# The mLSTM decode chunk in the middle of the prompt chunks, its state updates spread over two later steps, on one Trainium2 core

## The chip, the cores and the metric

The kernel runs on one core of a Trainium2 chip. The metric is device time in microseconds (us) from one call to its end. Three runs of the kernel before took 2697.43, 2702.18 and 2701.71 us; the median is 2701.71.

## What is computed

One layer of a decoder: a normed and modulated input goes through one wide projection, whose columns feed two groups of heads, retention and mLSTM. Their outputs are joined and go through the output projection, a residual, and a gated MLP with a short convolution. There are 2048 prompt tokens (16 chunks of 128) and 8 decode sequences of 4 tokens each (32 rows), which have states of their own. The change is in the mLSTM part, per head and chunk:

```python
b = jnp.cumsum(fc, axis=-1)
logw = jnp.where(causal, b[..., :, None] - b[..., None, :] + ic[..., None, :], -jnp.inf)
inter = b + m[..., None]
mt = jnp.maximum(inter, jnp.max(logw, axis=-1))
s = jnp.einsum('bhtd,bhsd->bhts', qc, kc) * jnp.exp(logw - mt[..., None])
wi = jnp.exp(inter - mt)
num = (wi[..., None] * jnp.einsum('bhtd,bhde->bhte', qc, C)
       + jnp.einsum('bhts,bhse->bhte', s, vc))
den = wi * jnp.einsum('bhtd,bhd->bht', qc, n) + jnp.sum(s, axis=-1)
h = num / jnp.maximum(jnp.abs(den), jnp.exp(-mt))[..., None]
C = wc[..., None, None] * C + jnp.einsum('bhsd,bhse->bhde', kc * wk[..., None], vc)
```

q and k come from the projection through a causal convolution of width 4 and silu; h is normed per head and gated. A prompt chunk needs the state C of the chunk before it. The decode sequences need only their own states from memory, so their chunk can be worked on at any point.

## The kernel before

The program has stages one behind the other: the modulation (`phase_ada`), retention (`phase_ret`), mLSTM (`phase_mls`), the output projection (`phase_out`), and the two halves of the MLP. Each engine has its own instruction list; semaphores order them. All weights are kept as two half-precision parts, and a product is made in three passes (`three_passes`, lines 336 to 338).

`phase_mls` (line 1189 on) goes through 17 chunks: 16 prompt chunks, then the decode chunk as number 16. It is a pipeline in steps. In step c TensorE projects chunk c and works on the attention of chunk c - 1, in this order: the q and k columns of chunk c (`project_cols`, twice), `decays` of chunk c - 1 (L1376 to L1384), the v rows of chunk c (`project_rows`), `scores` of chunk c - 1 (L1394), the gate rows of chunk c (`project_gates`), the output-gate rows of chunk c, `outputs` of chunk c - 1 (L1404, L1405; and the state's product, L1408). For the decode chunk the v and output-gate rows are one group of four narrow products (`project_decode`, L347).

VectorE in step c: `token_cols` (L1636), `mask_exponent` (L1648), `weigh_keys` (L1641), `weigh_queries` (L1654), `probs` (L1710) of chunk c - 1; then of chunk c `forget` (L1676), `convolve` (L1662, 24 operations), `rows` (L1682 to L1704), `silu` (L1672); then `norm_y` of chunk c - 1 (L1716 to L1736), its `state` (L1741), and `gate` (L1747). `decays` of the next step waits for the state and for silu of its chunk. In steps 2 to 12 a search for the maximum of a piece of w_up (L1777) stands between two steps.

ScalarE makes the exponentials and the tanh of both chunks and moves the projections out of PSUM (`conv_in` L1501, `decode_gate` L1527, `decode_v` L1519, `copy_v` L1533). GpSimd makes one small power per chunk (L1863). SP issues all DMAs in one fixed order: the inputs h (`load_h`), the results (`save_y`), the w_up pieces, and at the end w_out (L1306) and what `phase_out` needs first.

Behind step 16 the decode chunk has a part of its own: for each of the 8 sequences TensorE makes the state's product for four heads (L1471), between them the outputs (L1475 and L1476, one head per sequence), and VectorE writes the new state (L1849) and masks the keys of a later sequence (L1840).

PSUM has eight banks. `m_prj` has two (the projections), `m_small` one, `m_att` five: bank 0 for transposes and scores, 1 and 2 for the exponents and the state's products (`s_of`), 3 and 4 for the outputs (`o_of`). The products of the decode states lay in banks 1 and 2 and, every other sequence, in `m_prj` (`sb_of`).

## Time and profile before

| | us |
|---|---|
| median of 3 runs | 2701.71 |
| span of the profiled execution | 2697.6 |
| TensorE busy (PE) | 2461.4 (91%) |
| VectorE busy (DVE) | 1864.8 (69%) |
| ScalarE busy (ACT) | 911.2 (34%) |
| GpSimd busy (POOL) | 403.5 (15%) |

The profiled execution is another one than the three timed runs. Its span goes from its first to its last instruction; no separate time is given for it. The mLSTM stage has its first projection at 575.5 us and its last VectorE operation at 1127.22 us; the output stage's first VectorE operation starts at 1135.95 us.

In the rows below PE is TensorE's matmuls and PEld its weight loads, DVE VectorE, ACT ScalarE, POOL GpSimd, SP the engine that issues DMAs. L1376 is line 1376 of the kernel. "out<-in" names the tiles written and read. An fp32 product shows as two records.

### The profile page before, as it was taken

The page shows a single profiled execution, that of the slowest core. Times are in us where ns is not written, and L with a number is a line of the kernel's source. Part 1 is how long each engine was busy: PE and PEld are TensorE (multiplying, and loading weights), DVE is VectorE, ACT ScalarE, POOL GpSimd, SP SyncE. Part 2 cuts the span into 40 slices and gives each one's busy share as a digit, 9 for nine tenths or more (in the row PEclk, how much of TensorE's full clock was granted, in tenths as well). Part 3 has the DMA queues.
Part 4 walks back from the last instruction along what each step waited for, and adds up shares of the span by engine and source line. Part 5 has one row for each costly group of instructions (what it writes and reads, how often), then busy time and mean ns, then how long its engine had stood idle before and what let it go on. Part 6 is the DMA issues. An engine that isn't in the chain of part 4 may idle for free. (4 is left out here: it accounts for less than half of the span.)

```text
span 2697.6 us, 44581 instructions
## 1 busy us (share of the span) xinstructions
PE 2461.4 (91%) x17104; PEld 1521.1 (56%) x17104; DVE 1864.8 (69%) x3831; ACT 911.2 (34%) x1383; POOL 403.5 (15%) x384
## 2 busy tenths in 40 slices
PE   3899999879989999599969999999999998889997
PEld 1455555567667786455536666666666663334443
DVE  4555555446888886578867777777767668787666
ACT  1433333214444444144432222222222224332222
POOL 0132322300000000012242212221222200000000
PEclk7999999989999999699989999999999999999999
DMA  7434443460242311333412221222122217543323
GB/s 260 154 106 140 160 144 109 141 204 21 86 159 102 132 55 38 114 125 108 133 45 74 80 75 49 73 79 75 50 78 73 75 47 237 183 145 106 106 86 94
DMA packets 209320, 291.36 MB, mean 108 GB/s; under 512 B 19727, under 2 KB 146239, under 8 KB 207027
## 3 DMA queue, kind: packets, MB, share of 16 engines
q1 hardware_dynamic: 208933, 289.72, 33.0%
q8 instruction: 71, 1.16, 0.2%
q14 instruction: 46, 0.38, 0.0%
q10 hardware_dynamic: 270, 0.10, 0.0%
HBM read 214.48 MB, written 75.29 MB: 107 GB/s over the span
## 5 line engine op out<-in xcount | busy, mean ns | idle before, releaser
L2586 PE MATMUL py<-h_parts,w_heads 128*128 128x384 f16 (+1 forms) x792 | 246.0, 311 | 19.6 <-DVE u_p L2741 19.6
L2587 PE MATMUL py<-h_parts,w_heads 128*128 128x384 f16 (+1 forms) x792 | 245.8, 310 | 0.0
L2588 PE MATMUL py<-h_parts,w_heads 128*128 128x384 f16 (+1 forms) x792 | 245.8, 310 | 0.0
L336 PE MATMUL prj<-w_heads,h_parts_t 128*128 128x512 f16 x512 | 195.8, 382 | 12.6 <-PEq L451 6.2
L337 PE MATMUL prj<-w_heads,h_parts_t 128*128 128x512 f16 x512 | 195.6, 382 | 0.0
L338 PE MATMUL prj<-w_heads,h_parts_t 128*128 128x512 f16 x512 | 195.3, 382 | 0.0
L336 PE MATMUL m_prj<-m_h,w_heads 128*128 128x128 f16 (+1 forms) x1088 | 179.1, 218 | 12.5 <-DMA m_h<-h_parts 11.2
L2586 PE MATMUL px<-h_parts,w_heads 128*128 128x384 f16 (+1 forms) x528 | 164.4, 311 | 17.5 <-PEq L1884 17.5
L337 PE MATMUL m_prj<-m_h,w_heads 128*128 128x128 f16 (+1 forms) x1088 | 179.1, 217 | 0.0
L338 PE MATMUL m_prj<-m_h,w_heads 128*128 128x128 f16 (+1 forms) x1088 | 179.0, 217 | 0.0
L2587 PE MATMUL px<-h_parts,w_heads 128*128 128x384 f16 (+1 forms) x528 | 164.5, 311 | 0.0
L2588 PE MATMUL px<-h_parts,w_heads 128*128 128x384 f16 (+1 forms) x528 | 164.4, 311 | 0.0
L2586 PE MATMUL pz<-h_parts,w_heads 128*128 128x384 f16 (+1 forms) x528 | 163.9, 310 | 0.0
L2587 PE MATMUL pz<-h_parts,w_heads 128*128 128x384 f16 (+1 forms) x528 | 163.9, 310 | 0.0
L2588 PE MATMUL pz<-h_parts,w_heads 128*128 128x384 f16 (+1 forms) x528 | 163.9, 310 | 0.0
L336 PE MATMUL d_pm<-d_w,w_heads 128*128 128x512 f16 x392 | 149.5, 381 | 13.9 <-DVE w_heads L2450 13.7
L2445 ACT ACTIVATE w_heads<-d_a,mscale 128x896 f16<-128x896 f32 (+1 forms) x87 | 88.3, 1015 | 203.9 <-PE d_pm L338 196.8
L2913 POOL TENSOR_TENSOR u_vz<-u_val,u_cv 128x384 f32<-128x384 f32 (+1 forms) x66 | 60.3, 914 | 627.0 <-DVE u_cv L2781 412.8
L337 PE MATMUL d_pm<-d_w,w_heads 128*128 128x512 f16 x392 | 149.2, 381 | 0.0
L338 PE MATMUL d_pm<-d_w,w_heads 128*128 128x512 f16 x392 | 149.1, 380 | 0.0
L2450 DVE SCALAR_TENSOR_TENSOR w_heads<-d_a,mscale,w_heads 128x896 f16<-128x896 f32 (+1 forms) x87 | 97.1, 1116 | 65.3 <-ACT w_heads L2445 65.3
L2781 DVE SCALAR_TENSOR_TENSOR u_cv<-w_heads,u_conv,u_cv 128x768 f32<-128x768 f32 x132 | 122.3, 926 | 2.9 <-ACT u_cv L2684 0.3
(553 smaller groups left out, 6022.6 us busy)
## 6 DMA issues: line engine op xcount, KB each, us to landing
C_new<-in_w_up_dram SPq DMA_DIRECT2D x11, 2048.0 KB, 7.6
w_heads<-in_w_up_dram SPq DMA_DIRECT2D x44, 512.0 KB, 5.5
d_a<-act_cols SPq DMA_DIRECT2D x174, 128.0 KB, 2.4
act_cols<-w_heads SPq DMA_DIRECT2D x44, 384.0 KB, 2.4
win_raw<-in_w_ada_dram SPq DMA_DIRECT2D x8, 2048.0 KB
first_a<-in_w_down_dram SPq DMA_DIRECT2D x22, 512.0 KB, 3.8
first_a<-in_w_down_dram SPq DMA_DIRECT2D x44, 256.0 KB, 3.4
wa<-in_w_ada_dram SPq DMA_DIRECT2D x4, 2048.0 KB, 11.3
```

The lines of the kernel that those rows point to most:

```text
L336: nc.tensor.matmul(out, left[0], right[0], start=(k == 0), stop=False)
L337: nc.tensor.matmul(out, left[0], right[1], start=False, stop=False)
L338: return nc.tensor.matmul(out, left[1], right[0], start=False, stop=last)
L2445: self.nc.scalar.activation(to, of, ACT.Copy, scale=self.a_scale(n // self.J)).then_inc(self.a_hi, 1)
L2450: self.nc.vector.scalar_tensor_tensor(out=lo, in0=of, scalar=self.a_scale(n // self.J), in1=hi, op0=ALU.mult, op1=ALU.subtract).then_inc(s ...
L2586: nc.tensor.matmul(out, left[0], right[0], start=(start and k == 0), stop=False, skip_group_check=True)
L2587: nc.tensor.matmul(out, left[0], right[1], start=False, stop=False, skip_group_check=True)
L2588: last = nc.tensor.matmul(out, left[1], right[0], start=False, stop=(k == KC // 2 - 1), skip_group_check=True)
L2781: ins = nc.vector.scalar_tensor_tensor(out=cv[:, 0:n], in0=ub[:, t:t + n], scalar=cw[:, u, j:j + 1], in1=cv[:, 0:n], op0=ALU.mult, op1=ALU ...
L2913: last = nc.gpsimd.tensor_tensor(of_half(vz, g, 1), by_pair(ov, g), of_half(cv, g, 1), ALU.mult)
```

## The change

The chunks get a new order: twelve prompt chunks (0 to 11), then the decode chunk as number 12, then the other four prompt chunks as 13 to 16. `DEC` is 12, `prompts(c)` and `chunk(c)` turn the new number into the prompt count.

- Step 12 projects the decode chunk and step 13 works on its attention. Its outputs (`decode_outputs`) stand at the end of step 13. Its states are not made there; VectorE only masks the keys of the first two sequences.
- The eight state updates are made four in step 14 and four in step 15. TensorE makes the products of two sequences behind `decays` and of two more behind `scores` (`state_products`), in banks 2 to 4 of `m_att`. VectorE writes the first two states ahead of `probs` and the other two behind `convolve` (`new_states`). Ahead of `outputs` TensorE waits for all four.
- Step 16 is the last prompt chunk's; the stage ends with `decays`, `scores`, `outputs`, `norm_y` and `state` of that chunk. The transposes of the last convolution rows stand between its `decays` and its `scores`.
- SP's order follows: h and y by the new numbers, the new states saved behind their steps. The two halves of w_out are requested one by one, each when the projection that uses the part of the weight tile which it overwrites is done for the last time (quarter 0, quarter 1). The rows for the output stage follow when the last output-gate projection is done.
- For that, the weight tile `w_heads` (and `wide` for w_out) is laid out quarter by quarter: `p (q i k n)` instead of `p (i k n)`. Each quarter is one contiguous run in a partition.
- The exponential of the decay is written in place (`dexp` goes away), and some decode tiles lie in `prep.raw`, which is free by then. Steps 12 to 16 are written out on the engines that had them in loops.

```diff
-    core.w_heads = core.heads[:].rearrange("p (i k n) -> p i k n", i=2, k=KC)
+    core.w_heads = core.heads[:].rearrange("p (q i k n) -> p q i k n", q=4, i=2, k=KC)
...
-        dexp = sb("decay_exp", [P, H, P])
+        wi_d = sb("wi_dec", [P, H, NS])
...
-        qm, km = sb("m_q_masked", [P, H, DB, NS]), sb("m_k_masked", [NS, 2, H, HD])
+        km = sb("m_k_masked", [NS, 2, H, HD])
+        late = prep.raw[:].rearrange("p k n -> p (k n)")
+        v_d = late[0:NS, 1024:1024 + H * HE].rearrange("p (h e) -> p h e", h=H)
+        ktw_d = late[0:NS, 1024 + H * HE:1024 + H * HE + W].rearrange("p (h e) -> p h e", h=H)
+        qm = late[:, 2048 + H * HE:3072 + H * HE].rearrange("p (h b t) -> p h b t", h=H, b=DB)
+        DEC, LAST = 12, NCH
+        rows_of = lambda c: NS if c == DEC else P
+        chunk = lambda c: c - (c > DEC)
+        row = lambda c: SEQ if c == DEC else chunk(c) * P
+        prompts = lambda c: c - 1 if isinstance(c, int) and c > DEC else c
...
-        sb_of = lambda b, i: s_of(i) if b % 2 == 0 else prj[:, i // 2, (i % 2) * HE:(i % 2 + 1) * HE]
+        at_slice = lambda n: att[:, 2 + n // 3, (n % 3) * HE:(n % 3 + 1) * HE]
+        sb_of = lambda b, i: at_slice(4 * (b % 2) + i)
...
+            def late_h(c):
+                sp.wait_ge(s["gates_done"], c - 1)
+                if c - 2 == DEC:
+                    sp.wait_ge(s["dec_done"], 1)
+                else:
+                    sp.wait_ge(s["g_done"], prompts(c - 2) + 1)
+                at = NCH if c == DEC else chunk(c)
+                sp.dma_start(h[:, c % 2, :, :, 0:rows_of(c)], core.h1[at][:, :, :, 0:rows_of(c)]).then_inc(s[f"h_in{c % 2}"], 16)
+            def late_y(c):
+                sp.wait_ge(s["y_here"], c + 1)
+                sp.dma_start(core.y[row(c):row(c) + rows_of(c), W:2 * W], fl(y[0:rows_of(c)])).then_inc(s["y_saved"], 16)
+            for c in (8, 9):
+                late_y(c)
+                late_h(c + 4)
+                load_piece(c + 1)
+            late_y(10)
+            late_h(14)
+            late_y(11)
+            late_h(15)
+            late_y(12)
+            late_h(16)
+            late_y(13)
+            for b in range(4):
+                sp.wait_ge(s["sb_here"], b + 1)
+                sp.dma_start(io["mC_s"][0, b].rearrange("h d e -> d h e"), C_new[:, b, :, 0:HD]).then_inc(s["saved"], 16)
+            late_y(14)
             sp.wait_ge(prep.parts_free, 16 * 3)
-            sp.wait_ge(s["dec_done"], 1)
-            wide = core.wide.rearrange("p (i k n) -> p i k n", i=2, k=KC)
+            wide = core.wide.rearrange("p (q i k n) -> p q i k n", q=2, i=2, k=KC)
             for q in range(2):
-                sp.dma_start(wide[:, :, :, q * 512:(q + 1) * 512], core.wp_out[q]).then_inc(s["saved"], 16)
+                sp.wait_ge(s[("mq_done", "mk_done")[q]], LAST + 1)
+                sp.dma_start(wide[:, q], core.wp_out[q]).then_inc(s["saved"], 16)
+            for b in range(4, DB):
+                sp.wait_ge(s["sb_here"], b + 1)
+                sp.dma_start(io["mC_s"][0, b].rearrange("h d e -> d h e"), C_new[:, b, :, 0:HD]).then_inc(s["saved"], 16)
+            sp.wait_ge(s["g_done"], NCH)
+            sp.wait_ge(s["y_saved"], 16)
+            sp.dma_start(core.y0, core.y[0:P]).then_inc(s["saved"], 16)
...
+            late_y(15)
+            late_y(16)
+            sp.wait_ge(s["state_here"], NCH)
+            sp.dma_start(io["mC_p"][0, 0].rearrange("h d e -> d h e"), C[:, :, 0:HD]).then_inc(s["saved"], 16)
...
-            with pe.Fori(1, NCH // 2 - 1) as i:
+            with pe.Fori(1, 5) as i:
...
+            step(11, P, P, 1, 6)
+            step(12, NS, P, 0, 7)
+            def decode_outputs(c):
+                pe.wait_ge(s["qm_here"], 1)
+                pe.wait_ge(s["v_here"], c + 1)
+                pe.wait_ge(s["probs_here"], c + 1)
+                pe.wait_ge(s["state_in"], 16)
+                pe.wait_ge(s["y_here"], c)
                 for i in range(H):
...
                     for e in range(DB):
+                        pe.matmul(o_of(i, NS), qm[:, i, e, :], C_s[:, e, i, :], start=(e == 0), stop=False)
+                    last = pe.matmul(o_of(i, NS), pr[0:NS, i, 0:NS], v_d[:, i, :], start=False, stop=True)
+                last.then_inc(s["o_done"], 1)
+            def state_products(first, c):
+                pe.wait_ge(s["y_here"], c)
+                pe.wait_ge(s["state_here"], prompts(c))
+                for b in (first, first + 1):
+                    pe.wait_ge(s["km_here"], b + 1)
+                    if b >= 2:
+                        pe.wait_ge(s["sb_here"], first)
+                    for i in range(H):
+                        last = pe.matmul(sb_of(b, i), km[:, b % 2, i, :], v_d[:, i, :], start=True, stop=True)
+                    last.then_inc(s["sb_done"], 1)
+            def late_step(c, first=None):
+                Ta, buf = rows_of(c - 1), c % 2
+                pe.wait_ge(s[f"h_in{buf}"], 16 * (c // 2 + 1))
+                project_cols(0, c, P, buf)
+                project_cols(1, c, P, buf)
+                decays(c - 1, Ta)
+                if first is not None:
+                    state_products(first, c - 1)
+                project_rows(2, c, P, buf)
+                scores(c - 1, Ta)
+                if first is not None:
+                    state_products(first + 2, c - 1)
+                project_gates(c, P, buf)
+                project_rows(3, c, P, buf)
+                if first is not None:
+                    pe.wait_ge(s["sb_here"], first + 4)
+                (decode_outputs if c - 1 == DEC else outputs)(c - 1)
+            late_step(13)
+            late_step(14, 0)
+            late_step(15, 4)
+            late_step(16)
+            decays(LAST, P)
+            pe.wait_ge(s["g_tanh"], LAST + 1)
+            pe.wait_ge(s["v_here"], LAST + 1)
             pe.wait_ge(s["mt_here"], 2)
...
             for k in range(KC):
...
+                last = pe.transpose(prj[0:27, k // 4, (k % 4) * P:(k % 4 + 1) * P], mt[:, k, :], core.ident[:])
             last.then_inc(s["mt_turned"], 1)
+            scores(LAST, P)
+            outputs(LAST)
...
-            def step(c, T, Ta, steps, between=None):
+            def mask_k(b):
+                if b >= 2:
+                    dve.wait_ge(s["sb_done"], b - 1)
+                nc.vector.tensor_scalar(km[:, b % 2], ktw_d, of_seq[:, b:b + 1], None, ALU.mult).then_inc(s["km_here"], 1)
+            def new_states(first):
+                for b in (first, first + 1):
+                    dve.wait_ge(s["sb_done"], first + 2)
+                    for i in range(H):
+                        last = nc.vector.scalar_tensor_tensor(out=C_new[:, b, i, :], in0=C_s[:, b, i, :], scalar=wi_d[:, i, b * DS + DS - 1:b * DS + DS],
+                                                              in1=sb_of(b, i), op0=ALU.mult, op1=ALU.add)
+                    last.then_inc(s["sb_here"], 1)
+                    if b + 2 < DB:
+                        mask_k(b + 2)
+            def mask_queries(c):
+                dve.wait_ge(s["qwi_here"], c + 1)
+                nc.vector.tensor_tensor(qm, qwi[:, :, 0:NS].unsqueeze(2).broadcast_to([P, H, DB, NS]), seq_cols[:].unsqueeze(1).broadcast_to([P, H, DB, NS]), ALU.mult).then_inc(s["qm_here"], 1)
+            def step(c, T, Ta, steps, between=None, first=None):
                 token_cols(c - 1, Ta)
-                mask_exponent(c - 1, Ta, mfar_p)
+                mask_exponent(c - 1, Ta, mfar_s if Ta == NS else mfar_p)
                 weigh_keys(c - 1, Ta)
                 weigh_queries(c - 1, Ta)
+                if Ta == NS:
+                    mask_queries(c - 1)
+                if first is not None:
+                    new_states(first)
                 probs(c - 1, Ta)
                 forget(c, T)
                 convolve(c, T, steps)
+                if first is not None:
+                    new_states(first + 2)
                 rows(c, T, steps)
                 silu(c, T)
-                if T == NS:
+                norm_y(c - 1, Ta, steps)
+                if Ta == P:
                     state(c - 1)
-                norm_y(c - 1, Ta, steps)
-                if T == P:
-                    state(c - 1)
+                if Ta == NS:
+                    dve.wait_ge(s["ktw_here"], c)
+                    mask_k(0)
+                    mask_k(1)
                 gate(c, T)
...
+            with dve.Fori(10, 12) as c:
...
+            steps = Steps(dve, s["steps"], base.n + 11 * per)
+            nc.vector.memset(v_d, 1.0)
+            step(DEC, NS, P, steps)
+            nc.vector.tensor_copy(mt[:, :, 3:27].rearrange("p k (b j) -> p k b j", j=3), mbs[:, :, :, DS:DS + 3]).then_inc(s["mt_here"], 1)
+            find_max(10)
             dve.wait_ge(s["piece_maxed"], UPIECES)
             nc.vector.tensor_reduce(core.wred[:, 0:1], core.wmax[:], AX.X, ALU.max).then_inc(s["pool_ask"], 1)
+            step(13, P, NS, steps)
             dve.wait_ge(s["pool_all"], 2)
             power_of_two(nc, steps, core.wred[:, 1:2], core.up_scale[:, 0:1], core.up_scale[:, 1:2], core.wbits[:], room=2)
             steps.then(nc.vector.tensor_scalar(core.up_kv[:], core.up_scale[:, 1:2], core.hinv[:, 1:2], None, ALU.mult))
+            step(14, P, P, steps, first=0)
+            step(15, P, P, steps, first=4)
+            step(16, P, P, steps)
+            dve.wait_ge(s["mbt_here"], NCH)
+            nc.vector.tensor_copy(mt[:, :, 0:3], mb[:, :, 0:3]).then_inc(s["mt_here"], 1)
+            token_cols(LAST, P)
+            mask_exponent(LAST, P, mfar_p)
+            weigh_keys(LAST, P)
+            weigh_queries(LAST, P)
+            probs(LAST, P)
+            norm_y(LAST, P, steps)
+            state(LAST)
```

## Rows read from the trace of the kernel before

**Rows 1.** Stretches: length, busy PE, PEld, DVE, ACT, POOL (instructions), clock, DMA, GB/s.

```profile
1012.60:1042.50 29.90, 28.64 (x294) 21.64 (x295) 19.58 (x71) 12.90 (x26) 1.44 (x2) 0.94 0.07 14
...
1088.50:1101.70 13.20, 7.30 (x40) 6.31 (x41) 9.06 (x34) 0.59 (x2) 1.01 (x1) 0.50 0.31 113
...
1105.40:1119.50 14.10, 13.39 (x103) 11.61 (x103) 7.56 (x26) 0.00 (x0) 0.00 (x0) 0.96 0.24 75
```

**Rows 2.** TensorE's timeline, first transposes of `decays`: start, length, engine, line, tiles.

```profile
954.92 0.63 PE L1376 MATMUL m_att<-identity,m_qk 128*128 128x128 f32 x4
...
1043.74 0.63 PE L1376 MATMUL m_att<-identity,m_qk 128*128 128x128 f32 x4
...
1072.02 0.66 PE L1376 MATMUL m_att<-identity,m_qk 128*128 128x128 f32 x4
...
1088.52 1.01 PE L1376 MATMUL m_att<-identity,m_qk 128*32 128x128 f32 x4 [4.42 <-DVE C L1741]
```

**Rows 3.** VectorE's timeline, last operation of the mLSTM stage.

```profile
1127.22 0.19 DVE L1857 COPY n_s<-C_new 128x32 f32<-128x32 f32 x1
```

**Rows 4.** Timeline of one prompt step, 1032 to 1071 us, TensorE and VectorE.

```profile
1032.88 0.22 PE L336 MATMUL m_prj<-m_h,w_heads 128*128 128x128 f16 x1
...
1045.79 0.39 PE L336 MATMUL m_prj<-w_heads,m_h 128*128 128x512 f16 x1
...
1053.21 0.38 PE L336 MATMUL m_prj<-w_heads,m_h 128*128 128x512 f16 x1
...
1058.39 0.39 PE L1404 MATMUL m_att<-C,q_wi 128*128 128x129 f32 x2
...
1061.07 0.18 PE L336 MATMUL m_prj<-m_h,w_heads 128*128 128x32 f16 x1
...
1054.36 0.28 DVE L1676 SCALAR_TENSOR_TENSOR gate_rows<-gate_rows 4x128 f32<-4x128 f32 x1 [1.50 <-ACT gate_rows L1546]
...
1061.34 0.28 DVE L1682 SCALAR_TENSOR_TENSOR gate_rows<-gate_rows 4x128 f32<-4x128 f32 x1
...
1064.83 0.87 DVE L1716 BATCH_NORM_STATS2 m_bn<-m_att 128x6 f32<-128x128 f32 x4
...
1070.67 1.11 DVE L1741 SCALAR_TENSOR_TENSOR C<-C,wi,m_att 128x129 f32<-128x129 f32 x4
```

**Rows 5.** Timeline of the decode step, VectorE and ScalarE.

```profile
1074.20 1.13 DVE L1648 SCALAR_TENSOR_TENSOR decay_mat<-m_att,token_cols,mfar_pt 128x128 f32<-128x128 f32 x4 [0.27 <-PE m_att L1384]
...
1086.98 0.41 DVE L1672 SCALAR_TENSOR_TENSOR m_qk<-conv_tanh,conv_out 128x256 f32<-128x256 f32 x1
...
1083.42 0.95 ACT L1527 ACTIVATE m_gate_tanh<-m_prj,mls_scales 32x256 f32<-32x256 f32 x2
```

**Rows 6.** Timeline of VectorE in a step with a search for the maximum.

```profile
959.93 1.12 DVE L1648 SCALAR_TENSOR_TENSOR decay_mat<-m_att,token_cols,mfar_pt 128x128 f32<-128x128 f32 x4
```

**Rows 7.** TensorE's timeline in the decode tail: outputs, then state products.

```profile
1106.48 1.95 PE L1475 MATMUL m_att<-C_s,m_q_masked 128*32 128x129 f32 x16
...
1108.69 1.15 PE L1471 MATMUL m_att<-m_v,m_k_masked 32*128 32x129 f32 x8
```

**Rows 8.** VectorE's timeline in the decode tail: four state operations, then a mask.

```profile
1101.77 1.13 DVE L1849 SCALAR_TENSOR_TENSOR C_new<-C_s,wi,m_att 128x129 f32<-128x129 f32 x4 [1.85 <-PE m_att L1471]
1102.82 0.47 DVE L1840 TENSOR_SCALAR m_k_masked<-k_weighted,m_of_seq 32x512 f32<-32x512 f32 x1
```

**Rows 9.** A pause in an early prompt step: TensorE's timeline, and the stretch behind it.

```profile
680.59 1.20 PE L1394 MATMUL m_att<-m_qk 128*128 128x128 f32 x8 [3.71 <-DVE k_weighted L1641]
...
680.50:690.00 9.50, 9.41 (x59) 6.35 (x60) 5.77 (x20) 8.21 (x20) 0.34 (x1) 0.82 0.55 221
```

**Rows 10.** DMAs: w_out's time to landing, the stage's last issue, TensorE's wait at 575 us.

```profile
DMA to landing us min/median/max: 13.3/13.4/13.4
...
1129.98 0.32 SPq L1330 DMA_DIRECT2D out_mn_s_dram<-n_out  x1
...
PE m_prj L336 <- DMA m_h<-h_parts: 11.2, 1, 11.2
```

144 lines of the change are left out of this document (34 added, 110 removed).

## The prediction

> **What bounds the kernel now.** I read the forty slices first: TensorE is at nine tenths nearly everywhere and falls only at stage borders. One such dip is where the mLSTM stage ends, so I took a table by stretches of that stage [rows 1]. In a prompt step of it TensorE is busy for 28.64 of 29.90 us. From the 1088.5th us on the picture turns: granted clock 0.50, TensorE busy 7.30 of 13.20 us. That is the decode chunk alone at the end of the stage, which the change moves.
>
> The step has a natural mark, the first transposes of `decays` on TensorE [rows 2]. I call it D11 for chunk 11 and so on: D11 is 954.92, D14 1043.74, D15 1072.02, D16 1088.52. The last VectorE operation of the stage ends at 1127.41 [rows 3]. So from D11 to the stage's last VectorE operation the kernel before takes 172.5 us: 88.8 for three prompt steps, 28.3 for the next, 16.5 for the decode step, 38.9 for the end. The steps up to D11 are the same in both kernels.
>
> Inside a step two loops are nearly equally long. I read them from D14 [rows 4]. TensorE: `decays` until +2.05, then the v projection, scores and gates until +9.47, the output-gate projection (5.2) until +14.65, twelve products of `outputs` until +17.33. Then come two column projections; those ahead of D14 took from 1032.88 to 1043.74, so 10.8 to 10.9 us, which ends at +28.1. VectorE: `forget` at +10.6, convolution until +17.6, rows and silu until +21.1, `norm_y` until +26.9, the state until +28.0. The next `decays` needs both. TensorE is without a gap here, so whatever is added to it in a step lengthens the step.
>
> **The change, part by part.** I rebuild the same stretch, D11 to the last VectorE operation, in the new order.
>
> *Step 12 is now the decode step.* The nearest thing is the old decode step from D15 [rows 5]. There the exponents start at +2.18, `m_gate_tanh` ends at +12.35, silu starts at +14.96. In step 12 a search for the maximum of a w_up piece stands ahead of them on VectorE, as it does at D11 now, where the exponents start at +5.01 [rows 6]. So everything behind is 2.83 later: the tanh ends at +15.2. The two column projections of chunk 13, which the old kernel did not have at this point, wait for it and take 10.9, until +26.1. The state ends at 18.1 + 5.84 + 1.04 = +25.1, under them. D11 to D12: 26.1. The bounds are 25.2 (VectorE alone) and 29 (what such a step with a search takes now).
>
> *Step 13, decode outputs.* TensorE sets it: `decays` 2.5 (an estimate: the 2.05 of a prompt chunk and four products more), v projection 5.2, scores 0.5, gates 1.3, gate projection 5.2, then the decode outputs, then 10.8 of column projections. One head of the decode outputs takes from 1106.48 to 1108.69, 2.21 us, near full clock [rows 1, 7]; four take 8.85. D12 to D13: 34.4, bounds 33.5 and 36. The last search for the maximum lies on VectorE under the v projection: the exponents start at about +5, the keys are weighed by +6.3, and TensorE wants them at +7.7. So it is free with 1.4 us to spare; without that cover it would cost the 2.8 by which it delays VectorE. `mask_queries` behind it has until the decode outputs, +14.7.
>
> *Steps 14 and 15, four states each.* TensorE gets, four times, the four key products of one sequence, 1.1 us each [rows 7], so 4.2 to 4.4 per step in two pairs. Then there is a wait that is new: ahead of `outputs`, TensorE waits until the fourth state is written, because the products of the states now lie in the banks of the outputs. VectorE gets to its second pair only behind the convolution. With both pairs in it the gates end at 9.5 + 4.2 = +13.75, `forget` starts 1.15 behind that (+14.85), the convolution with its copy ends 6.98 later (+21.8), and two states with one mask between them take 1.05 + 0.40 + 1.05 [rows 8], so the fourth is there at +24.4. TensorE has ended the gate projection at +19.0. It stands for 5.4 us; queued behind it are the outputs (2.7) and both column projections (10.8) of the next chunk, and no other work of TensorE is ahead. So the step has 24.45 + 2.7 + 10.8 = 38.0 us. The recurrence on VectorE, 24.4 + 0.4 + 3.5 + 5.84 + 1.04 = 35.2, stays below. The first pair of states (2.9 us on VectorE) lies ahead of `probs` and is free: it ends at +8.6 and scores come at +10.3.
>
> A pause also costs clock. Where TensorE stands for 3.71 us in an earlier prompt step, the granted clock of the 9.5 us behind it is 0.82 [rows 9]: a spell at the lower of the two levels, 1.2 GHz, which costs 0.18 x 9.5 = 1.7. I add 1.7 for each of the two new pauses, which are longer; bounds 0 and 3.4. Each of the steps 14 and 15: 39.7.
>
> *Step 16* is a prompt step with nothing behind it. The column projections fall away, and the recurrence is left: D15 to D16 28.3, as D14 to D15 now. The old decode step had 16.5 there. This is part of the price: the longest chain now runs beside an idle TensorE, from +17.3 on. Bounds 28.2 and 29.9.
>
> *The end.* The prompt chunk's remainder replaces that of the decode chunk: 38.9 now. By the rows at full clock: `decays` 2.05, exponents and keys until 3.9, scores 1.1, `probs`, the output products 1.8, `norm_y` 5.84, state 1.04: 15.0. At half clock every product on that chain doubles and the eight transposes of the conv rows lie ahead of the scores (eight such products take 1.2, [rows 9], twice that at half clock): 19.3. The clock in the old decode tail is 0.50 [rows 1], after a pause of 4.4 us; here it is 11 us. I take 19.0. By the Trainium skill (TensorE: Matmul & The Clock Gate, What's actually happening) the array goes to its lower clock after idling and back to the upper one once it has been busy; taken at its most favourable the tail would be the 15.0 and the whole 4 us shorter. The trace has both: 0.50 first and 0.96 later in the same old tail [rows 1]; it was the first 13 us that were slow, and the new tail is not much longer.
>
> Sum: 26.1 + 34.4 + 39.7 + 39.7 + 28.3 + 19.0 = 187.2 against 172.5: **+14.7**.
>
> *Queues and borders.* SP issues four of the eight state saves in step 14, the others behind w_out. The w_out quarters need the column projections of chunk 16 done, near D15; their 4 MB took 13.4 us to land, and the y, x and gate rows take another 5 us behind chunk 16's gate projection. That is 25 us ahead of the stage's end: no cost. The save of y(15) waits behind the conv rows, about D16 + 10, and lands by +13; the last y is written at +16 or later. At the end fewer saves are queued: the last one was issued at 1129.98, though VectorE had ended at 1127.41 [rows 3, 10]. I give that -1.2, bounds -3 and +1. The new weight tile (one 16 KB run per partition instead of 1 KB pieces) speeds no stall: the w_mls quarters land 30 us ahead of their use, and the wait at that border is for `m_h` [rows 10]. Cost 0, bounds -2 and +1. The buffers taken away and the loops written out change no instruction's length: 0.
>
> Total: +13.5. The profiled execution has a span of 2697.6 us; the median of the runs is 2701.7, 4.1 above it. Predicted: 2701.7 + 13.5 = **2715.2 us**.
>
> **The rivals.**
> *Longer slow spells.* Each pause of 5.4 us could bring a spell of twice the length seen in [rows 9], over the outputs and half of the column projections, and one more would come in step 12: 2 x 1.7 + 2.9 more, 2721.5. For it: the old tail stayed at 0.50 for over 10 us after 4.4 us of idling. Against: that tail had little work, these steps have 13 us without a gap.
> *The pause is not there.* If VectorE's second pair came before the gate projection ends, the steps 14 and 15 would have 28.2 + 4.2 = 32.4 each, 14.6 less in all: 2700.6, no change. It decides at +19.0: the fourth state would have to be written 5.4 us earlier. Against it is the written order: the second pair is behind 24 convolution operations that cannot start before the gates.
> *TensorE has slack that its busy share hides.* Overlapping records could make it look fuller than it is; then state products and pause would both lie under the recurrence, steps 14 and 15 would stay at 28.3, and the shorter tail would be a net gain: 187.2 - 22.8 = 164.4 against 172.5, with the border -9.3, **2692.4**, faster. It decides where the column projections end against the state: +28.1 against +28.0 now. Against it: the first product of each group starts where the last group's cadence ends [rows 4].
>
> **How the numbers follow.** Forecast 0.65, longer spells 0.17, no pause 0.11, hidden slack 0.07. 0.2% is 5.4 us, about what a measurement of this kernel can tell from no change. Slower: 0.82; within: 0.11; faster: 0.07. With every term at its lower bound the stretch would be 13 us shorter than forecast, with every term at its upper one 13 us longer; they will not all go one way. I take 11 below, and above it 9, which holds the longer spells: 2704 to 2724. That leaves out the last two cases, 0.18.
>
> **What would show it.** Distances of the first `decays` transposes: about 26, 34, 40, 40 and 28 us, and some 19 to the stage's end. In steps 14 and 15 TensorE idle for about 5.4 us between the gate projection and the first output product, released by VectorE's write of `C_new`, and a granted clock below 1 behind it. In step 16 TensorE idle for some 11 us ahead of the last `decays`. Wrong would be: no such idle time, or steps 14 and 15 below 34 us; or a difference that lies outside the mLSTM stage.

## The result, and the profile after

| | before | after |
|---|---|---|
| median | 2701.94 (4 runs, 2697.43 to 2702.40) | 2715.26 (4 runs, 2714.26 to 2715.66) |
| span of the profiled execution | 2697.6 | 2713.8 |
| mean granted clock | 0.960 | 0.957 |

The ratio is 1.0055, with a 95% interval of 1.0041 to 1.0069: 13.3 us slower. Forecast were 13.5 us more and 2715.2 us. Every ratio in this document is of fast runs alone: two of the 25 runs of the kernel before beside experiments 9 to 11 took 2759.55 and 4015.07 us, at a granted clock of 0.913 and 0.61, and are left out.

The marks again, now at L1407: the first transposes of `decays` on TensorE's timeline, D11 to D16 (before: [rows 2]).

```profile
953.32 0.63 PE L1407 MATMUL m_att<-identity,m_qk 128*128 128x128 f32 x4 [0.93 <-issue]
...
979.83 0.60 PE L1407 MATMUL m_att<-identity,m_qk 128*32 128x128 f32 x4
...
1014.18 0.60 PE L1407 MATMUL m_att<-identity,m_qk 128*128 128x128 f32 x4
...
1055.92 0.61 PE L1407 MATMUL m_att<-identity,m_qk 128*128 128x128 f32 x4
...
1097.94 0.61 PE L1407 MATMUL m_att<-identity,m_qk 128*128 128x128 f32 x4
...
1126.02 1.09 PE L1407 MATMUL m_att<-identity,m_qk 128*128 128x128 f32 x4 [10.60 <-DVE C L1801]
```

VectorE's timeline around the end of the stage: the write of the last y, the last operation of the stage, the first of the output stage (before: [rows 3]).

```profile
1141.18 1.37 DVE L1794 TENSOR_SCALAR m_y<-m_att,m_mean_var,m_rr 128x128 f32<-128x128 f32 x4 [0.59 <-DMA mixed<-m_y]
...
1144.42 0.18 DVE L1929 COPY n_s<-C_new 128x32 f32<-128x32 f32 x1
1149.47 0.06 DVE L2225 MEMSET o_minus_half<- 128x1 f32 x1 [4.87 <-PEq L165]
```

The distances are 26.5, 34.35, 41.7, 42.0, 28.1 and, up to the end of the last operation at 1144.60, 18.6 us. That is 191.3 against 172.5. Forecast were 26.1, 34.4, 39.7, 39.7, 28.3 and 19.0.

Stretches of the kernel after (columns as in [rows 1]): steps 13 to 16, the end, then the v projection of step 14, and the outputs behind its pause.

```profile
979.83:1014.18 34.35, 34.35 (x370) 26.38 (x368) 24.38 (x78) 11.84 (x23) 1.43 (x2) 1.00 0.06 19
...
1014.18:1055.92 41.74, 36.39 (x349) 28.71 (x346) 25.33 (x90) 13.12 (x26) 1.06 (x1) 0.88 0.15 45
1055.92:1097.94 42.02, 37.06 (x348) 28.67 (x346) 24.55 (x88) 13.13 (x26) 1.01 (x1) 0.88 0.12 35
1097.94:1126.02 28.08, 17.48 (x125) 11.54 (x122) 19.04 (x70) 12.32 (x25) 1.01 (x1) 0.90 0.59 207
1126.02:1144.60 18.58, 10.64 (x57) 8.93 (x57) 9.65 (x37) 2.57 (x7) 1.01 (x1) 0.68 0.09 29
1016.00:1025.00 9.00, 9.00 (x45) 4.88 (x44) 5.26 (x16) 4.72 (x13) 0.00 (x0) 0.81 0.00 0
1039.80:1045.20 5.40, 5.36 (x25) 5.30 (x26) 5.11 (x21) 0.51 (x2) 0.00 (x0) 0.50 0.00 0
```

Step 13 has no idle time of TensorE and a clock of 1.00. Steps 14 and 15 have 5 us of idle time each and a clock of 0.88. This idle time is the forecast one. The timeline of TensorE has the first of the new state products (L1510), and then the first output product of step 14 and of step 15, with what releases it.

```profile
1016.12 1.97 PE L1510 MATMUL m_att<-outw_raw,m_k_masked 32*128 32x129 f32 x16
...
1039.84 0.58 PE L1435 MATMUL m_att<-C,q_wi 128*128 128x129 f32 x1 [5.35 <-DVE C_new L1849]
...
1082.86 0.58 PE L1435 MATMUL m_att<-C,q_wi 128*128 128x129 f32 x1 [4.96 <-DVE C_new L1849]
```

VectorE's timeline of step 14 gives the cause of the pause: `forget`, the 24 operations of the convolution, and only then the two states.

```profile
1030.30 0.28 DVE L1736 SCALAR_TENSOR_TENSOR gate_rows<-gate_rows 4x128 f32<-4x128 f32 x1 [3.68 <-ACT gate_rows L1606]
1030.51 6.62 DVE L1722 SCALAR_TENSOR_TENSOR conv_out<-conv_in,conv_w_half,conv_out 128x128 f32<-128x128 f32 x24
1037.25 1.12 DVE L1849 SCALAR_TENSOR_TENSOR C_new<-C_s,wi_dec,m_att 128x129 f32<-128x129 f32 x4
1038.68 1.10 DVE L1849 SCALAR_TENSOR_TENSOR C_new<-C_s,wi_dec,m_att 128x129 f32<-128x129 f32 x4
```

The fourth state ends at 1039.78, 25.6 us behind D13 (forecast 24.4), and the first product of the outputs starts at 1039.84.

What is not as forecast is in the last two stretches of the table. The v projection of step 14 took 6.98 us (its products start at 1018.02 and end at 1025.00); that of step 13 took 5.36. It stands ahead of the pause and right behind work without a gap, yet its stretch has a clock of 0.81. In step 15 it took 7.92, and the 16 state products ahead of it 2.69 us instead of the 1.97 of step 14.

### The profile page after: what moved, and what is told of

Same layout as the page of the kernel before. It is cut to its first block and busy times, and to the rows that moved or that the text cites. A ratio compares the mean times of both kernels' runs of the same rounds, so it can differ in the third digit from the quotient of the medians.

```text
span 2713.8 us, 44428 instructions
## 1 busy us (share of the span) xinstructions
PE 2466.2 (91%) x17104; PEld 1524.0 (56%) x17104; DVE 1866.6 (69%) x3832; ACT 911.2 (34%) x1383; POOL 403.1 (15%) x384
## 5 line engine op out<-in xcount | busy, mean ns | idle before, releaser
L2657 PE MATMUL py<-h_parts,w_heads 128*128 128x384 f16 (+1 forms) x792 | 246.7, 311 | 19.6 <-DVE u_p L2812 19.6
```

Of the source, the lines that this page charges most:

```text
L2657: nc.tensor.matmul(out, left[0], right[0], start=(start and k == 0), stop=False, skip_group_check=True)
```

## The experiments

Step 14 is the distance from D13 to D14, step 15 the one from D14 to D15, as in the prediction. "Ratio" is always to the kernel before, with its 95% interval. The length of a projection is from the start of its first product to the end of its last; that of the outputs is from their first product to the first of the column projections behind them. The kernel before had medians of 2700.84, 2700.96 and 2700.20 us beside the three groups of runs (experiments 1 to 4, 5 to 8, 9 to 11), so the medians can be set beside each other. The time of a profiled execution lay 1.8 to 1.9 us above its span in each.

### 1. The second pair of states ahead of the convolution

```diff
                 probs(c - 1, Ta)
+                if first is not None:
+                    new_states(first + 2)
                 forget(c, T)
                 convolve(c, T, steps)
-                if first is not None:
-                    new_states(first + 2)
```

> The changed kernel with one edit: in the steps 14 and 15 VectorE writes the second pair of states behind probs, ahead of forget and the convolution, no longer behind it. Theory (the wait ahead of outputs costs its full length, and a clock spell behind it): TensorE's pauses of 5.35 and 4.97 us vanish, outputs fall from 5.3 and 4.4 us back to 2.7, and the distances of decays in the steps 14 and 15 from 41.7 and 42.0 us to about 34 (32.5 plus the slow v projection ahead of it, if that stays); the kernel takes 14 to 18 us less than the changed one, 2698 to 2701 us, level with the kernel before. Rival (TensorE has slack that its busy share hides, the pause lies beside a wait of VectorE): no more than 3 us less, about 2713. If the v projection is still slow (7 to 8 us instead of 5.4) in a step that has no pause, its spell comes from what stands right ahead of it, not from the pause.

Measured: 2698.07 us (11 runs), ratio 0.9994 (0.9985 to 1.0003), 17 us less than after. Stretches of steps 14 and 15, and of step 14's v projection:

```profile
1014.21:1048.37 34.16, 33.76 (x348) 26.29 (x346) 24.74 (x90) 13.37 (x27) 1.06 (x1) 0.95 0.06 19
1048.37:1082.03 33.66, 33.66 (x345) 26.32 (x346) 24.55 (x89) 12.63 (x26) 1.01 (x1) 0.95 0.13 41
1018.03:1025.07 7.04, 7.04 (x27) 3.01 (x27) 3.58 (x12) 4.20 (x13) 0.00 (x0) 0.76 0.00 0
```

The pauses are gone and outputs take 2.7 us. With one edit the change is level with the kernel before: the new wait, and the clock behind it, are the loss. But the v projection is slow (7.04 us, clock 0.76) in both steps, though the pauses are gone; the longest idle time of TensorE left in them is 0.41 us, ahead of the `decays` of step 15.

### 2. The state updates left out

```diff
-                if first is not None:
-                    state_products(first, c - 1)
...
-                if first is not None:
-                    state_products(first + 2, c - 1)
...
-                    pe.wait_ge(s["sb_here"], first + 4)
...
```

On VectorE, not shown, the masks 2 to 7 and the state operations go too, and zeros are written to the new states: the kernel leaves out the new decode states.

> The changed kernel without the state updates' work: the eight products of the keys and values on TensorE, the masks 2 to 7 and the new states on VectorE and the wait ahead of outputs are left out (zeros are written to the new states, so these outputs are not the reference's); order, layout and saves stay. Theory (the two steps are made longer by these products, the pause and the clock around them): the distances of the steps 14 and 15 fall from 41.7 and 42.0 us to 28.2 to 29.5, the v projections go back to 5.4 us, and the kernel takes 25 to 28 us less than the changed one, about 2688 us; then moving the chunk by itself gains 14 us on the kernel before. Rival (the steps behind the decode chunk are long for another reason, such as the layout or the saves): 10 to 15 us less, with the v projections still at 7 to 8 us.

Measured: 2690.37 us (5 runs), ratio 0.9962 (0.9949 to 0.9976), 24.5 us less than the kernel after in experiment 5, just under the 25 to 28 that were expected. The two steps:

```profile
1015.63:1043.77 28.14, 28.14 (x317) 22.26 (x314) 21.00 (x74) 13.01 (x26) 1.06 (x1) 1.00 0.07 24
1043.77:1071.86 28.09, 28.09 (x314) 22.27 (x314) 21.48 (x75) 13.00 (x26) 1.01 (x1) 1.00 0.15 48
```

Both steps are what [rows 4] gave for a prompt step, at a clock of 1.00. So everything that makes them long belongs to the state updates. The last sentence of the theory was wrong in its size and in its meaning: 10.5 us below the kernel before, not 14, and that kernel does pay for the updates in its tail, so this is no gain of moving the chunk.

### 3. TensorE works through its pause

```diff
                 if first is not None:
+                    pe.wait_ge(s["probs_here"], c)
+                    for n in range(22):
+                        pe.matmul(att[:, 0, :], w[:, 3, 0, n % KC, 0:P], w[:, 3, 0, n % KC, :], start=True, stop=True)
                     pe.wait_ge(s["sb_here"], first + 4)
```

> The changed kernel with 22 products without use (half precision, 512 columns, into the bank that probs has read) ahead of the wait in the steps 14 and 15, so that TensorE works through its pause. Theory (the clock behind the pause falls because TensorE stands still): the distance between gate projection and outputs stays 5 us, but outputs take 2.7 us instead of 5.3 and 4.4 and what follows has a granted clock near 1; the kernel takes 3 to 4.5 us less than the changed one, about 2711. Rival (the clock there has nothing to do with the pause): 0 less, outputs still at 4.4 to 5.3 us. A third way: the products outlast the pause, then up to 1 us more per step.

Measured: 2709.73 us (5 runs), ratio 1.0037 (1.0023 to 1.0050): 5.1 us less than the kernel after in experiment 5. TensorE's timeline of step 14, the products without use and the first outputs:

```profile
1033.92 4.91 PE L1530 MATMUL m_att<-w_heads 128*128 128x512 f16 x22
1039.43 0.49 PE L1435 MATMUL m_att<-C,q_wi 128*128 128x129 f32 x2 [0.60 <-DVE C_new L1852]
```

and the stretches of both steps and of step 14's v projection:

```profile
1015.41:1052.94 37.53, 36.93 (x371) 27.96 (x368) 25.26 (x90) 13.00 (x26) 1.06 (x1) 1.00 0.13 38
1052.94:1090.08 37.14, 36.92 (x371) 27.93 (x368) 24.45 (x88) 13.12 (x26) 1.01 (x1) 1.00 0.14 42
1019.23:1024.59 5.36, 5.36 (x27) 2.62 (x27) 3.59 (x12) 4.20 (x13) 0.00 (x0) 1.00 0.00 0
```

Outputs begin no sooner (5.5 us behind the gate projection) and take 2.8 us instead of 5.3. The clock behind the pause falls because TensorE stands still: this is the rule of the Trainium skill that the prediction weighed (TensorE: Matmul & The Clock Gate, What's actually happening), and the trace agrees. The steps are 4.2 and 4.9 us shorter than in the first trace of the kernel after, more than expected, because both v projections take 5.36 us here (and the state products ahead of the second 1.95 instead of 2.69). The first of them stands ahead of every edit: up to it, this kernel and the kernel after are the same.

### 4. The layout alone, on the kernel before

```diff
-    core.w_heads = core.heads[:].rearrange("p (i k n) -> p i k n", i=2, k=KC)
+    core.w_heads = core.heads[:].rearrange("p (q i k n) -> p q i k n", q=4, i=2, k=KC)
...
-                sp.dma_start(w[:, :, :, q * W:(q + 1) * W], core.wp_mls[q]).then_inc(core.w_mls_in[q], 16)
+                sp.dma_start(w[:, q], core.wp_mls[q]).then_inc(core.w_mls_in[q], 16)
```

> The kernel before with one part of the change: the weight tiles for the mLSTM projections and for w_out laid out quarter by quarter (one run of 16 KB or 32 KB per partition); order and requests as before. Theory (no stall goes with it): the same time as the kernel before within 1.5 us, though SP issues the four loads in 2 us instead of 15.8. Rival (the loads' pieces of 1 KB held up the DMAs of the border ahead of the mLSTM stage and of the output stage): 2 to 4 us less than the kernel before, seen in an earlier start of the mLSTM stage or in a shorter border behind it.

Measured: 2700.82 us (11 runs) against 2700.84, ratio 1.0000 (0.9991 to 1.0009). SP's issues of the four loads, on its timeline:

```profile
520.97 2.07 SPq L756 DMA_DIRECT2D w_heads<-w_mls_parts  x4
```

The kernel before has this:

```profile
520.29 15.80 SPq L756 DMA_DIRECT2D w_heads<-w_mls_parts  x4
```

The issue is cheaper by 13.7 us, and nothing waits for it: the first projection of the stage starts at 575.69 against 575.52 and waits for `m_h` as in [rows 10].

### 5. The kernel after, once more

> The changed kernel once more, unchanged, beside the kernel before. In its first trace the v projections of the steps 14 and 15 took 6.98 and 7.92 us instead of 5.36; with the second pair early they were slow without any pause, with the pause filled they were not slow at all, though nothing ahead of the first of them differs. Theory (a slow spell there comes and goes from one execution to the next, with the moment at which the step starts): in this trace one or both v projections take another time than 6.98 and 7.92 us, while the outputs behind the pauses are slow again (over 4 us instead of 2.7), and the median stays within 2 us of 2715.3. Rival (the state products ahead of it always bring the spell, and the filled pause took it away): 6.9 to 8 us again in both.

Measured: 2714.86 us (5 runs), ratio 1.0054 (1.0040 to 1.0067). Steps 14 and 15, then their v projections:

```profile
1014.39:1054.75 40.36, 35.01 (x349) 28.59 (x346) 25.32 (x90) 13.12 (x26) 1.07 (x1) 0.92 0.15 46
1054.75:1096.84 42.09, 37.12 (x349) 28.52 (x346) 24.55 (x88) 13.13 (x26) 1.01 (x1) 0.88 0.12 34
1018.21:1023.56 5.35, 5.35 (x27) 2.61 (x27) 3.58 (x12) 4.20 (x13) 0.00 (x0) 1.00 0.00 0
1059.04:1067.23 8.19, 8.19 (x27) 3.32 (x27) 3.54 (x11) 3.72 (x11) 0.00 (x0) 0.65 0.00 1
```

The same program, and the first v projection is at full clock, the second slower than in the first trace (8.19 us). Outputs took 5.3 and 4.4 us again, and once more in experiment 6, which has the same steps. So the clock behind a pause is a cost in all three traces that have the pause unfilled; the spell at the v projection comes and goes.

### 6. The small saves last

```diff
+            late_y(15)
+            late_y(16)
+            sp.wait_ge(s["state_here"], NCH)
+            sp.dma_start(io["mC_p"][0, 0].rearrange("h d e -> d h e"), C[:, :, 0:HD]).then_inc(s["saved"], 16)
             sp.wait_ge(s["mout_here"], 2)
             sp.dma_start(io["mconv_p"][0, 0], mout[0:3, :]).then_inc(s["saved"], 16)
...
-            late_y(15)
-            late_y(16)
-            sp.wait_ge(s["state_here"], NCH)
-            sp.dma_start(io["mC_p"][0, 0].rearrange("h d e -> d h e"), C[:, :, 0:HD]).then_inc(s["saved"], 16)
```

> The changed kernel with the four small saves (convolution rows and running maxima, in pieces of a few bytes) moved on SP from ahead of the last two saves of y to behind the save of the prompt state. Theory (they are why the save of the 15th y landed late, and their place ahead of the end is why the border to the output stage fell from 8.5 to 4.9 us): VectorE's wait of 0.59 us for that save in the end of the stage is gone, and the border grows by about 3 us; 2 to 3 us more than the changed kernel, about 2717.5. Rival (the border does not depend on them): border still 4.9 us, the whole 0.6 us less.

SP's issues of the kernel after at the end of the stage (start, time over the group, count), the first and the last of the four small saves and the last two saves of y:

```profile
1133.65 0.28 SPq L1351 DMA_DIRECT2D out_mconv_p_dram<-outw_raw  x1
...
1134.66 0.30 SPq L1355 DMA_DIRECT2D out_mm_s_dram<-mo_s  x1
1135.00 8.65 SPq L1317 DMA_DIRECT2D mixed<-m_y  x2
```

Measured: 2717.16 us (5 runs), ratio 1.0062 (1.0049 to 1.0076), 2.3 more than the kernel after in experiment 5. With five runs of each, whose ranges overlap (2713.35 to 2716.94 and 2714.47 to 2719.74), the times alone do not settle this difference; the trace does for the border. VectorE's timeline at the end:

```profile
1139.97 1.37 DVE L1794 TENSOR_SCALAR m_y<-m_att,m_mean_var,m_rr 128x128 f32<-128x128 f32 x4
1143.21 0.18 DVE L1929 COPY n_s<-C_new 128x32 f32<-128x32 f32 x1
1151.58 0.06 DVE L2225 MEMSET o_minus_half<- 128x1 f32 x1 [8.19 <-PEq L165]
```

The wait for the save of the 15th y (0.59 us in the kernel after) is gone, and the border has 8.19 us of idle time instead of 4.87. It was 8.54 in the kernel before, whose order also has these four behind the last y: their place is what the border hangs on. The convolution rows are runs of 4 KB; only the two saves of running maxima hold single numbers, pieces of 4 bytes. By the Trainium skill (DMA: Bandwidth & Descriptors, Specifications) transfers under 512 bytes don't reach the line rate. The trace puts the time elsewhere: in the last 4.9 us of this border the DMA engines move nothing, and in the kernel after they move nothing in the 4.3 us ahead of the landing of the 15th y, whose save took 6.1 us from issue to landing (2.0 for the last y). The two stretches, experiment 6 and then the kernel after:

```profile
1146.60:1151.50 4.90, 0.00 (x0) 0.00 (x0) 0.00 (x0) 0.00 (x0) 0.00 (x0) 0.50 0.00 0
...
1136.70:1141.00 4.30, 0.95 (x9) 0.76 (x7) 2.43 (x16) 0.00 (x0) 1.01 (x1) 0.98 0.00 0
```

So what is long is the time from the last bytes moved to the completion. Why it is, and which of the four saves brings it, no run shows.

### 7. A version that beats both

```diff
+        last_of = lambda i: prj[:, i // 2, (i % 2) * HE:(i % 2 + 1) * HE]
+        sb_of = lambda b, i: last_of(i) if b == DB - 1 else at_slice(4 * (b % 2) + i)
...
+            pe.wait_ge(s["km_here"], DB)
+            for i in range(H):
+                last = pe.matmul(last_of(i), km[:, 1, i, :], v_d[:, i, :], start=True, stop=True)
+            last.then_inc(s["sb_done"], 1)
             decays(LAST, P)
...
-            find_max(10)
+            find_max(9)
+            step(13, P, NS, steps, last_max=True)
             dve.wait_ge(s["piece_maxed"], UPIECES)
...
-            step(13, P, NS, steps)
```

with the edit of experiment 1. Not shown are SP's new order (the 15th y ahead of the small saves, the w_up pieces by the moved searches), the waits of step 15 for three states instead of four, and the eighth state's write. `last_max` puts the last search behind silu of step 13; `find_max(9)` stood ahead of step 12.

> The changed kernel with the second pair of states early (as in the first experiment) and three more edits: the eighth sequence's product goes into TensorE's idle time of step 16 and its state write behind the gate there; the searches for the maximum that delayed VectorE in the steps 12 and 13 are moved (one behind step 12, the last into step 13 between silu and norm_y); and the save of the 15th y is issued ahead of the small saves. Theory: step 12 falls from 26.5 to about 23.5 us, because the tanh that TensorE's column projections wait for comes 2.8 us earlier; step 15 is 1.1 us shorter; the wait of 0.6 us in the end is gone. In all 4 to 5 us less than with the second pair early alone (2698.1), about 2693.5, 0.2 to 0.3% less than the kernel before. Rival (the search moved to step 13 delays norm_y there, or step 12 is bound by something else): 2697 to 2699.

Measured: 2693.46 us (9 runs), ratio 0.9973 (0.9964 to 0.9983), and once more in the tenth run: 2694.34 us (11 runs), 0.9977 (0.9968 to 0.9986). Step 12, step 15 and the end:

```profile
951.98:975.16 23.18, 18.65 (x266) 17.99 (x266) 17.45 (x78) 11.06 (x27) 1.01 (x1) 0.93 0.12 42
1043.69:1076.45 32.76, 32.76 (x337) 25.45 (x338) 23.50 (x85) 12.62 (x26) 1.01 (x1) 0.95 0.14 42
1104.56:1124.18 19.62, 12.19 (x57) 10.48 (x57) 10.69 (x41) 2.57 (x7) 1.01 (x1) 0.59 0.11 36
```

Step 12 went from 26.5 to 23.2 us, step 15 from 33.7 to 32.8, near the 23.5 and the 1.1 less that were expected, and the wait for the save of the 15th y is gone. The end has 19.6 us, within the 18.0 to 19.8 that it took in the other kernels (18.0 in experiment 6, 19.8 in experiment 3).

### 8, 10 and 11. TensorE works through the idle time of step 16

```diff
             late_step(16)
+            pe.wait_ge(s["probs_here"], LAST)
+            for f in range(44):
+                pe.matmul(att[:, 0, :], w[:, 2, 0, f % KC, 0:P], w[:, 2, 0, f % KC, :], start=True, stop=True)
             pe.wait_ge(s["g_tanh"], LAST + 1)
```

> The kernel of the run before with one edit: 44 products without use (half precision, 512 columns) in TensorE's idle time of some 11 us in step 16, ahead of the last decays. Theory (the end of the stage is slow at first because TensorE stood still before it): decays, conv rows and scores of the last chunk run at the upper clock, a granted clock near 1 instead of 0.68 from the last decays to the last VectorE operation, and this distance falls from 18.6 to between 15 and 16 us; the kernel takes 2.5 to 3.5 us less than without the products. Rival (the slow clock there comes from the light work of the end itself): granted clock still about 0.6 to 0.7 and 0 less. If the products outlast the idle time, up to 1 us of it is lost.

> The kernel of the seventh run once more (second pair early, searches and the eighth sequence moved), to be compared with the next one on the same chip: 2693.5 us, within 1.5.

> The kernel of the eighth run once more (44 products without use in the idle time of step 16). Its trace had the end of the stage 3.4 us shorter, but its median was not lower than without them (2693.67 against 2693.46). Theory (the gain is real and hidden by the scatter of the executions): 1.5 to 3.5 us below the run before this one, and a distance from the last decays to the last VectorE operation of 16.2 us again. Rival (what is won there is given back elsewhere, or only in the execution with the profile): within 1 us of the run before this one.

Measured: 2693.67 us (7 runs; 0.9973, 0.9962 to 0.9984) in the eighth run and 2692.79 (10 runs; 0.9975, 0.9965 to 0.9984) in the eleventh. The stretch from D16 to the last VectorE operation, with the products, in the eighth:

```profile
1104.65:1120.88 16.23, 8.70 (x57) 7.26 (x57) 10.52 (x41) 2.57 (x7) 1.01 (x1) 0.77 0.14 45
```

in the eleventh:

```profile
1109.05:1124.92 15.87, 7.18 (x57) 6.25 (x57) 10.49 (x41) 2.57 (x7) 1.01 (x1) 0.86 0.15 46
```

and without them, in the tenth:

```profile
1106.00:1125.72 19.72, 12.33 (x57) 10.63 (x57) 10.69 (x41) 2.57 (x7) 1.01 (x1) 0.59 0.11 36
```

The end is 3.4 and 3.8 us shorter in the two traces, so the idle time ahead slowed it. The granted clock is 0.77 and 0.86 instead of 0.59, below the 1 that was expected; the end of 16.2 and 15.9 us lies at the upper edge of the expected 15 to 16. The times don't settle it: 0.2 us more than without the products in the first pair of runs, 1.5 less in the second; all runs together, 2693.44 us (17 runs) with the products and 2694.33 (20 runs) without, 0.9 less, where single runs of either kernel lie up to 10 us apart. Whether 3 us of 2694 are gained is left open.

### 9. The state products behind the v projection

```diff
-                if first is not None:
-                    state_products(first, c - 1)
                 project_rows(2, c, P, buf)
+                if first is not None:
+                    state_products(first, c - 1)
```

on experiment 1's kernel.

> The kernel of the first experiment (second pair early) with one edit: in the steps 14 and 15 the first pair of state products stands behind the v projection, no longer between decays and it. So far the v projection was slow (7 to 8 us) in 9 of 12 cases behind the state products and never without them (5.35 us). Theory (the spell follows the light 32-row products directly behind the 4-row products of decays): v projection 5.35 us in both steps, the light work now stands behind it (pair, scores, pair, gates: 6.6 us), and a slow spell, if one comes, falls on the output-gate projection, 7 us instead of 5.35: the same time as the first experiment, or up to 3.4 us less if none comes; up to 1 us more per step for the second pair's wait for its mask. Rival (the spell belongs to this place in the step whatever stands there): v projection 7 us again.

Measured: 2705.07 us (10 runs), ratio 1.0018 (1.0008 to 1.0028), 7 us more than experiment 1, where the same time or up to 3.4 us less was expected. TensorE's timeline of step 14, first pair, scores, second pair:

```profile
1020.75 2.05 PE L1510 MATMUL m_att<-outw_raw,m_k_masked 32*128 32x129 f32 x16
1022.73 1.16 PE L1425 MATMUL m_att<-m_qk 128*128 128x128 f32 x8
1025.53 3.06 PE L1510 MATMUL m_att<-outw_raw,m_k_masked 32*128 32x129 f32 x16 [1.64 <-DVE C_new L1849]
```

The v projections take 5.35 us in both steps. The slow spell stands where the theory put it, and is longer: second pair 3.06 instead of 2.05 us, gates 2.74 instead of 1.51, output-gate projection 6.37 instead of 5.35, in all 3.3 us instead of 1.7, and the pause ahead of the second pair is 1.64 where up to 1 was expected. It is as long in step 15. Both steps take 37.2 us instead of 34.2 and 33.7. Here the slow stretch begins behind a pause, so this run shows that the v projection is fast without the products ahead of it, but not that the products alone slow what follows them.

## Why the prediction was right, and where it was not

The total was right: +13.5 forecast, +13.3 measured, and so was the main mechanism, the new wait. That the two totals lie 0.2 us apart is luck. Inside them, errors cancelled: the stage was 4.1 us longer than forecast, the border 2.5 shorter, and the steps began 1.6 earlier, for a reason that is no effect of the change.

- **Step 12** (26.1), **step 13** (34.4), **step 16** (28.3), **the end** (19.0): 26.5, 34.35, 28.1, 18.6. The decode outputs took 8.84 us where four times 2.21 gave 8.85. In step 12 the array stood 5.16 us ahead of scores, under the chain that the step was costed by. Experiment 7 shows that this chain is right: with the search gone the step lost 3.3 us, its 2.83 and a little.
- **The pause** (5.4 in each of the steps 14 and 15): 5.35 and 4.96, released by the fourth state. Experiment 1 takes it away and 17 us with it.
- **What a pause costs in clock** (1.7 for each, bounds 0 and 3.4) is the term that was mis-sized. Outputs behind the pauses took 5.3 and 4.4 us instead of 2.7, so 2.6 and 1.7: near the forecast, 4.3 against 3.4 in all. But another spell, ahead of the pause, cost 1.6 and 2.6 (v projection 6.98 and 7.92 instead of 5.36). The steps 14 and 15 were 38.0 + 1.7 each on paper; measured, without these spells they are 37.5 and 37.8, and the spells add 4.2 to each, above the upper bound of 3.4 (in step 15 another 0.7 lies in the state products, 2.69 us instead of 1.97).
- **Where the v projection's spell comes from.** With the state products directly ahead it was slow (7 to 8.2 us) in 14 of 18 cases. In the same places of the stage without them it took 5.34 to 5.36 us every time: in steps 13 and 16, with the products left out (experiment 2), and with them moved behind it (experiment 9). So in the steps 14 and 15 the products bring it, not the pause behind it. They are not enough by themselves: up to that point experiments 3, 5 and 6 and the kernel after are the same program, and two of the four were slow. By the Trainium skill (TensorE: Matmul & The Clock Gate, What's actually happening) the point at which the clock changes depends on the moment at which the products fall and varies between runs; experiment 5 agrees. Whether it is their 32 rows, their type or their number was not taken apart.
- **The spell is older than the change.** The kernel before has it as well, without any state product. Two v projections of it, in the steps from D13 and D14, and the `decays` ahead of the first:

```profile
1015.92:1022.96 7.04, 7.04 (x27) 3.05 (x27) 2.41 (x6) 4.72 (x13) 0.38 (x1) 0.76 0.00 0
...
1045.79:1051.14 5.35, 5.35 (x27) 2.61 (x27) 2.41 (x6) 4.01 (x12) 0.00 (x0) 1.00 0.00 0
...
1013.86 0.63 PE L1376 MATMUL m_att<-identity,m_qk 128*128 128x128 f32 x4 [1.39 <-issue]
```

  In all 13 traces a v projection was slow (6.6 to 8.3 us) in 39 of 65 cases where TensorE had stood for 0.8 to 1.5 us just ahead of `decays`, and in none of 112 with neither such a gap nor state products ahead. So either a short gap or the state products, together with the light products of `decays`, can bring it. The prediction's own row of such a step has a granted clock of 0.94 [rows 1]; it put the clock on long pauses alone.
- **The border** (-1.2, bounds -3 and +1): -3.7, outside the bounds. The prediction counted fewer saves in the queue. What mattered was whether the four small saves stand behind the last y (experiment 6).
- **The save of y(15)** (no wait): VectorE waited 0.59 us. It was issued at D16 + 9.0 and was there at D16 + 15.2 instead of + 13, behind the four small saves, and VectorE wanted it at + 14.6 instead of + 16.
- **The layout** (0): 0, experiment 4.
- **D11** came 1.6 us earlier than before, which no term had. Programs that are the same up to it had it at 953.3, 953.7, 952.6 and 954.6 (first trace, experiments 5, 6 and 3), so this is scatter between executions. So is what lies behind the output stage's first operation, 2.7 us of the spans' difference of 16.2: it took 1561.7 us in the kernel before and 1564.0 in experiment 4, 1564.3 in the kernel after and 1562.4 in experiment 5. Up to that operation the sum is +18.8 - 3.7 - 1.6 = +13.5.

Of the rivals, *the pause is not there* forecast 2700.6 for steps of 32.4 us; experiment 1 built that case and took 2698.1, with 33.7 to 34.2. *Hidden slack* fell: without a gap in TensorE's timeline, added work lengthened the step. *Longer slow spells* named a longer spell behind each pause and one in step 12; the spells cost 8.5 us where 3.4 were forecast, but half of that stood ahead of the pause, and the one in step 12, behind its 5.16 us of idle time, lay under the wait for the tanh.

## What to carry to other kernels

When work is spread over steps that a wait holds together, read the order on the engine that ends the wait, not only the room on the other: here one call ahead of the convolution instead of behind it was worth 17 us. Cost a pause of TensorE with the clock behind it, and compare the duration of the same projection with and without light work or a short gap right ahead of it, in the kernel before too: here both slowed it without a long pause. Look at where the small saves stand in the last queue of a stage: here the border was 3.3 us shorter with them ahead of the last y than behind it.

## What the runs showed of the hardware that was not expected

- A projection behind `decays` and 32-row fp32 products, with no gap or one of 0.4 us, ran 1.6 to 2.8 us longer in 14 of 18 cases, in one execution of a program and not in the next. Behind a gap of 0.8 to 1.5 us and `decays` alone it was longer in 39 of 65 cases.
- 22 products without use in a pause kept the clock at 1.00 in experiment 3, where outputs fell from 5.3 to 2.8 us; 44 in the longer idle time raised it from 0.59 to 0.77 and 0.86 behind it. Neither delayed what follows.
- Issuing four loads of 2 MB took SP 15.8 us with pieces of 1 KB in the tile and 2.0 us with one run of 16 KB per partition. It saved no time here.
- Four small saves at the end of the queue lengthened the border from 4.87 to 8.19 us, and in the last 4.9 us of it the DMA engines moved nothing; ahead of the last two saves of y they cost a wait of 0.6.
